# Attention probabilities divided before they are turned, values stationary in column halves

## What was changed

VectorE multiplies the exponentials of a batch by the reciprocal of their sums before they are turned (`shared`). The values are now the stationary operand: 64 columns for each group, written to the lower or upper half of the partitions of one bank, while the turned probabilities of 4 heads (512 columns, a strided view) stream. The result has the head dimension in partitions and tokens in columns, so that the output projection takes it after one copy by ScalarE (`attended`), and the two `catT` jobs of attention are gone. One `pv` job covers both groups of a query tile; there are two instead of four, and both lie at other places in the list. The first half of the output weights is loaded in two pieces, in the order of rows that the new layout wants. On VectorE the first batch is scaled ahead of the scores of the second batch and of the second gate.

```diff
--- before.py
+++ after.py
@@ -138,7 +138,8 @@
 
 
         kpad = lnp[:, 0, :].rearrange("p (g o n) -> p g o n", g=NG, o=2)
-        cat = lncat[:, 2 * D:2 * D + TT * D].rearrange("p (t n) -> p t n", t=TT)
+        attT = lncat[:, 2 * D:3 * D].rearrange("p (k n) -> p k n", n=TOK)
+        rec = lncat[:, 3 * D:4 * D].rearrange("p (t n) -> p t n", t=TT)
         mixa = sb("mixa", [P, 4 * NH * TOK])
         qhT = mixa[:, 0:1024]
         ih = mixa[:, 3072:4096].rearrange("p (t n) -> p t n", t=TT)
...
@@ -238,10 +239,10 @@
         STEPS = [("hT", t, i) for t in range(TT) for i in range(2)]
         STEPS += two_of("qa") + [("proj", "kv", 0)] + two_of("zf0") + two("score", 0) + two("score", 1)
         STEPS += two_of("zf1") + two("pT", 0) + two("score", 2)
-        STEPS += [("proj", "qh", 0), ("pv", 0, 0), ("proj", "qh", 1)] + two("pT", 1) + two("score", 3)
-        STEPS += [("proj", "ih", 0), ("pv", 1, 0), ("proj", "ih", 1)] + two("pT", 2) + two("kpT", 0)
-        STEPS += [("proj", "zg", 0), ("pv", 2, 0)] + two("kpT", 1) + two("aT", 0) + two("aT", 1) + two("pT", 3)
-        STEPS += [("proj", "zg", 1), ("pv", 3, 0), ("kv", 0, 0), ("kv", 1, 0), ("catT", 0, 0), ("catT", 1, 0)]
+        STEPS += two_of("qh") + two("pT", 1) + two("score", 3)
+        STEPS += [("proj", "ih", 0), ("pv", 0, 0), ("proj", "ih", 1)] + two("pT", 2) + two("kpT", 0)
+        STEPS += [("proj", "zg", 0)] + two("kpT", 1) + two("aT", 0) + two("aT", 1) + two("pT", 3)
+        STEPS += [("proj", "zg", 1), ("pv", 1, 0), ("kv", 0, 0), ("kv", 1, 0)]
         STEPS += [("kv", 0, 1), ("kv", 1, 1), ("mix", 1, (0, 0)), ("kv", 0, 2), ("kv", 1, 2), ("mix", 1, (0, 1))]
         STEPS += [("o", 0, 0), ("mix", 0, (0, 0)), ("mix", 0, (0, 1)), ("catT", 2, 0), ("o", 1, 0)]
         STEPS += [("mix", 0, (1, 0)), ("catT", 3, 0), ("mix", 0, (1, 1)), ("mix", 1, (1, 0)), ("mix", 1, (1, 1))]
@@ -327,11 +328,14 @@
             sp.wait_ge(s["proj_done"], 8)
             sp.wait_ge(s["bup_split"], 7)
             sp.dma_start(bup, bsplit).then_inc(s["bup_in"], 16)
-            for i in range(2):
-                sp.wait_ge(s["proj_done"], len(UNITS) - 3 + 2 * i)
-                sp.dma_start(wbuf[:, 1 + i, :].rearrange("p (k n) -> p k n", k=4),
-                             w_out_v[:, 4 * i:4 * i + 4, :]).then_inc(s["wout_in"], 16)
-            sp.wait_ge(s["attn_cat"], len(BATCH))
+            sp.wait_ge(s["proj_done"], len(UNITS) - 3)
+            for g in range(NG):
+                sp.dma_start(wbuf[g * DH:(g + 1) * DH, 1, :].rearrange("p (k n) -> p k n", k=QPG),
+                             w_out[0][g * QPG * DH:(g + 1) * QPG * DH, :].rearrange("(k p) n -> p k n", p=DH)).then_inc(s["wout_in"], 16)
+            sp.wait_ge(s["proj_done"], len(UNITS) - 1)
+            sp.dma_start(wbuf[:, 2, :].rearrange("p (k n) -> p k n", k=4), w_out_v[:, 4:8, :]).then_inc(s["wout_in"], 16)
+            for t in range(TT):
+                job_is_read(sp, ("pv", t, 0))
             sp.dma_start(lnp[:, 0, :], ln1_g[0].partition_broadcast(P)).then_inc(s["ln1_in"], 16)
             sp.dma_start(lnp[:, 1, :], ln1_b[0].partition_broadcast(P)).then_inc(s["ln1_in"], 16)
 
@@ -501,11 +505,17 @@
                 a.activation(es[:, b % 2, :], es[:, b % 2, :], ACT.Exp).then_inc(s["prob_ready"], 1)
 
             def probs_turned(b):
-                if b >= 2:
-                    job_is_done(act, ("pv", b - 2, 0))
+                if b == 2:
+                    job_is_done(act, ("pv", 0, 0))
                 for h in range(2):
                     job_is_done(act, ("pT", b, h))
                     read(a.copy(probT[b % 2][:, h * 512:(h + 1) * 512], job_bank(("pT", b, h))[:, :]), ("pT", b, h))
+
+            def attended(t):
+
+                job_is_done(act, ("pv", t, 0))
+                read(a.copy(attT[:, :, t * P:(t + 1) * P],
+                            job_bank(("pv", t, 0))[:, :].rearrange("p (k n) -> p k n", k=QPG)), ("pv", t, 0))
 
             def k_turned(d):
 
@@ -532,21 +542,16 @@
             probs(2)
             probs_turned(1)
             exps(1)
+            attended(0)
             probs(3)
             probs_turned(2)
             k_turned(0)
             k_turned(1)
             probs_turned(3)
+            attended(1)
             sig_out(0)
             sig_out(1)
 
-            def cat_turned(i):
-                job_is_done(act, ("catT", i, 0))
-                read(a.copy(hT[:, 2 * i:2 * i + 2, :].rearrange("p k n -> p (k n)"), job_bank(("catT", i, 0))[:, :]),
-                     ("catT", i, 0))
-
-            cat_turned(0)
-            cat_turned(1)
             preload(ACT.Sqrt)
             for t in range(TT):
 
@@ -754,19 +759,14 @@
                 link(v.tensor_tensor(es[:, b % 2, :], sink[:, g * QPG:(g + 1) * QPG], mx[:, :], ALU.subtract))
                 v.tensor_scalar(nm[:, b % 2, :], mx[:, :], -1.0, None, ALU.mult).then_inc(s["mx_ready"], 1)
 
-            def mixed(b):
-                t, g = BATCH[b]
+            def shared(b):
+
                 dve.wait_ge(s["prob_ready"], b + 1)
                 link(v.tensor_tensor(den[:, b % 2, :], den[:, b % 2, :], es[:, b % 2, :], ALU.add))
                 link(v.reciprocal(rden[:, b % 2, :], den[:, b % 2, :]))
-                job_is_done(dve, ("pv", b, 0))
-                w = slice(g * QPG * DH, (g + 1) * QPG * DH)
-                tick(v.tensor_tensor(cat[:, t, w].rearrange("p (j n) -> p j n", j=QPG),
-                                     job_bank(("pv", b, 0))[:, 0:QPG * DH].rearrange("p (j n) -> p j n", j=QPG),
-                                     rden[:, b % 2, :].unsqueeze(2).broadcast_to([P, QPG, DH]), ALU.mult))
-                settle()
-                dve.sem_inc(s["attn_cat"], 1)
-                dve.sem_inc(job_read[J["pv", b, 0] % 4], 1)
+                sc = score[b % 2].rearrange("p (j n) -> p j n", j=QPG)
+                v.tensor_tensor(sc, sc, rden[:, b % 2, :].unsqueeze(2).broadcast_to([P, QPG, TOK]),
+                                ALU.mult).then_inc(s["prob_shared"], 1)
 
             def masked(d):
                 for t in range(TT):
@@ -797,23 +797,23 @@
             gates(0)
             scores(0)
             rescaled(0)
+            shared(0)
             scores(1)
             gates(1)
-            mixed(0)
             scores(2)
             rescaled(1)
+            shared(1)
             q_in()
             scaled(0)
-            mixed(1)
             scores(3)
+            shared(2)
             scaled(1)
             unit_is_done(dve, "ih")
             tick(v.tensor_copy(ih[:, 0, :], proj_bank("ih", 0)[:, :]))
             v.tensor_copy(ih[:, 1, :], proj_bank("ih", 1)[:, :]).then_inc(proj_read[GI["ih"]], 1)
-            mixed(2)
+            shared(3)
             masked(0)
             masked(1)
-            mixed(3)
             dve.wait_ge(s["bup_in"], 16)
             states(0, 0)
             states(1, 0)
@@ -832,7 +832,7 @@
                 link(v.reciprocal(rr[:, t, :], rr[:, t, :]))
                 for h in range(NH):
                     tick(v.scalar_tensor_tensor(
-                        out=cat[:, t, HQ * DH + h * P:HQ * DH + (h + 1) * P],
+                        out=rec[:, t, h * P:(h + 1) * P],
                         in0=job_bank(("o", t, 0))[:, h * P:(h + 1) * P],
                         scalar=rr[:, t, h:h + 1], in1=gz[:, t, h * P:(h + 1) * P], op0=ALU.mult, op1=ALU.mult))
                 settle()
@@ -1060,12 +1060,15 @@
 
                 if part_ == 0 and n == 0:
                     pe.wait_ge(proj_read[GI["zg" if t == 0 else "ih"]], 1)
-                    pe.wait_ge(s["wout_in"], 32)
+                    pe.wait_ge(s["wout_in"], 48)
                 if n == 0:
-                    for i in ((0, 1), (2 + t,))[part_]:
-                        job_is_read(pe, ("catT", i, 0))
+                    if part_ == 0:
+                        for i in range(TT):
+                            job_is_read(pe, ("pv", i, 0))
+                    else:
+                        job_is_read(pe, ("catT", 2 + t, 0))
                 for k in range(4 * part_, 4 * part_ + 4):
-                    ins = mm(bank[4 + 2 * t + n][:, :], hT[:, k, t * P:(t + 1) * P],
+                    ins = mm(bank[4 + 2 * t + n][:, :], (attT if part_ == 0 else hT)[:, k, t * P:(t + 1) * P],
                              wbuf[:, 1 + k // 4, (k % 4) * D + n * 512:(k % 4) * D + (n + 1) * 512],
                              start=(k == 0), stop=(k == KT - 1))
                 if part_ == 1:
@@ -1160,12 +1163,8 @@
                     pe.wait_ge(s["x1_ready"], 2 * d + i + 1)
                     ins = turn(b, X, [(d, 4 * i + k) for k in range(4)])
                 elif kind == "catT":
-                    if d < 2:
-                        pe.wait_ge(s["attn_cat"], len(BATCH))
-                        ins = turn(b, cat, [(t, 2 * d + k) for k in range(2) for t in range(TT)])
-                    else:
-                        pe.wait_ge(s["rec_cat"], d - 1)
```

(23 more changed lines are left out.)

## What the kernel has to compute

```python
def windowed_gqa(q, k, v, sink):        # 8 query heads in 2 groups, head dimension 64
    ...
    sink_l = sink.astype(jnp.float32).reshape(g, r)[None, :, :, None, None, None]
    m = jnp.maximum(jnp.max(scores, axis=-1, keepdims=True), sink_l)
    e = jnp.exp(scores - m)
    p = e / (jnp.sum(e, axis=-1, keepdims=True) + jnp.exp(sink_l - m))
    out = jnp.einsum('bgrnqk,bnkgd->bnqgrd', p.astype(vb.dtype), vb)
    return out.reshape(b, s, N_Q_HEADS * ATTN_HEAD_DIM)

def hybrid_mixer(h, w_in, sink, lb, norm_g, w_out):
    ...
    return jnp.concatenate([attn.astype(h.dtype), rec], axis=-1) @ w_out
```

## The kernel as it stood

| | |
|---|---|
| time, median of 3 | 1114.07 us (1113.56 to 1114.4) |
| the profiled execution | 1114.36 us, its span 1112.0 us |
| TensorE matmuls busy | 1046.2 us (94%) |
| VectorE busy | 233.2 us (21%) |
| ScalarE busy | 174.4 us (16%) |
| mean granted TensorE clock | 0.994 |
| chain that ended last | PE 65%, DMA 25%, DVE 7% |
| read from HBM | 426.02 MB |

### Profiler output for the unedited kernel

One profiled execution on the slowest core, in us unless ns is written; L12 is line 12 of the kernel. 1 busy time (PEld: TensorE's weight loads), 2 busy tenths in 40 slices (PEclk: granted clock), 3 DMA queues, 4 the chain that ended last, 5 costly groups with the idle time before them and its releaser, 6 DMA issues.

```text
span 1112.0 us, 12603 instructions
## 1 busy us (share of the span) xinstructions
PE 1046.2 (94%) x5143; PEld 452.0 (41%) x5143; DVE 233.2 (21%) x650; ACT 174.4 (16%) x353; POOL 23.8 (2%) x31
## 2 busy tenths in 40 slices
PE   7999999999999999999999999999998999999995
PEld 6888756333333333333333333333333333333333
DVE  5167435211111111111111111111111111110114
ACT  2163212111111111111111111111111111110111
POOL 2500000000000000000000000000000000000000
PEclk8999999999999999999999999999999999999998
DMA  9731688999999999999999999999999999999993
GB/s 321 207 103 76 240 342 337 391 418 429 427 428 426 427 429 426 430 426 429 427 427 428 428 428 426 430 426 430 427 428 428 426 428 427 429 427 428 428 428 141
DMA packets 45919, 428.33 MB, mean 385 GB/s; under 512 B 4976, under 2 KB 18320, under 8 KB 21200
## 3 DMA queue, kind: packets, MB, share of 16 engines
q1 hardware_dynamic: 44336, 427.18, 92.2%
q10 hardware_dynamic: 1536, 0.43, 0.2%
HBM read 426.02 MB, written 1.05 MB: 384 GB/s over the span
## 4 chain that ended last, share of the span: by engine, by line
PE 65%; DMA 25%; DVE 7%; issue 2%; ACT 0%; DVEq 0%; SPq 0%; ACTq 0%
PE bank L1292 26%; DMA ring<-in_w_up_dram 17%; PE bank L1348 16%; PE bank L1040 8%; PE bank L1247 4%; DMA mixa<-in_w_up_dram 4%; DMA lncat<-in_w_up_dram 4%; PE bank L1068 3%; DVE wbuf L971 2%; PE bank L1333 2%; DVE wbuf L966 2%; PE bank L1255 2%; DVE wbuf L975 1%; DVE wbuf L965 1%; PE bank L1303 1%
## 5 line engine op out<-in xcount | busy, mean ns | idle before, releaser
L1292 PE MATMUL bank<-ring,wbuf 128*64 128x512 f32 x1280 | 285.5, 593 | 9.7 <-DMA ring<-in_w_up_dram 9.6
L1292 PEld LDWEIGHTS bank<-ring,wbuf 128*64 128x64 f32 x1280 | 90.3, 137 | 187.9 <-issue 161.6
L1348 PE MATMUL bank<-ring,wbuf 128*64 128x512 f32 x640 | 145.0, 595 | 0.0
L589 ACT ACTIVATE wbuf<-wbuf 128x256 f32<-128x256 f32 x64 | 26.6, 416 | 480.2 <-DVE wbuf L965 480.2
L956 DVE TENSOR_SCALAR hT<-iota_s,hT 128x64 f32<-128x64 f32 x62 | 12.9, 251 | 409.9 <-PE bank L1292 409.9
L965 DVE TENSOR_SCALAR wbuf<-bank 128x256 f32<-128x256 f32 x64 | 26.9, 420 | 337.7 <-PE bank L1292 337.7
L1292 PE MATMUL bank<-wbuf 128*64 128x512 f32 x384 | 88.7, 593 | 0.1
L1348 PEld LDWEIGHTS bank<-ring,wbuf 128*64 128x64 f32 x640 | 44.5, 137 | 82.0 <-issue 79.6
L1262 PE MATMUL bank<-wbuf,putT 64*128 64x512 f32 x264 | 65.6, 615 | 0.7 <-ACT wbuf L599 0.7
L1040 PE MATMUL bank<-hT,wbuf 128*128 128x256 f32 x272 | 62.4, 391 | 2.4 <-ACT hT L460 2.4
L1247 PE MATMUL bank<-X,hT 128*64 128x512 f32 x256 | 62.0, 605 | 0.1
(11 more groups left out here) (238 smaller groups left out, 747.0 us busy)
## 6 DMA issues: line engine op xcount, KB each, us to landing
ring<-in_w_up_dram SPq DMA_DIRECT2D x80, 2048.0 KB, 31.2
ring<-in_w_down_dram SPq DMA_DIRECT2D x40, 2048.0 KB, 31.0
wbuf<-in_w_up_dram SPq DMA_DIRECT2D x24, 2048.0 KB, 30.9
mixa<-in_w_up_dram SPq DMA_DIRECT2D x12, 2048.0 KB, 32.7
lncat<-in_w_up_dram SPq DMA_DIRECT2D x12, 2048.0 KB, 31.9
wbuf<-in_w_down_dram SPq DMA_DIRECT2D x12, 2048.0 KB, 32.7
wbuf<-in_w_in_dram SPq DMA_DIRECT2D x13, 1024.0 KB, 8.8
mixa<-in_w_down_dram SPq DMA_DIRECT2D x6, 2048.0 KB, 32.5
```

The lines of the kernel that those rows point to most:

```text
L589: a.activation(sig[:, w], glu[:, w], ACT.Sigmoid, scale=SIG_ALPHA).then_inc(s["sig_ready"], 1)
L1292: ins = mm(bank[n][c * SLOTS:(c + 1) * SLOTS, :], xT[:, k, :], wk[:, o:o + 512], start=(k == 0), stop=(k == KT - 1))
L1348: ins = mm(bank[2][c * SLOTS:(c + 1) * SLOTS, :], actT[:, at:at + SLOTS], wk[:, a * D + c * 512:a * D + (c + 1) * 512], start=(i == 0 and ...
```

## On the chip

The kernel needs nearly the same time, 0.37% less.

The changed kernel takes 1110.3 us (median of 6 runs, 1108.29 to 1111.27) against 1113.6 us for the kernel before beside it (6 runs, 1113.41 to 1114.4). The ratio of the two is 0.9963, 95% interval 0.9953 to 0.9972, so 3.1 to 5.2 us faster. The profiled execution took 1110.73 us, with a span of 1109.0 us and a mean granted clock of 0.992; before it was 1114.36, 1112.0 and 0.994.

The account below looks back on a forecast made before the run. TensorE was taken to bound the stretch between input and output projections; 5.2 us from value products plus 1.4 us from turning and wait gave 6.6 us less, all on the path: 1107.6 us, range 1106.4 to 1110.0.

Parts of the forecast that it names:

- TensorE is the limit there: Between input projections and output projection: waits run from matmul group to matmul group with hardly a gap, so TensorE bounds.
- Value products 5.2 us less: Attention's value products on TensorE: four at 1.73 us (6.92 us) become two, eight matmuls at 0.215 us, about 1.7 us.
- The rival, that the strided view streams slowly: Value products: strided probabilities stream slower; contiguous columns would take 0.9 to 1.2 us per product; no separate chance given.
- Turning and wait 1.4 us less: Before the second state product: the attention output's turning (1.09 us) and 0.42 us idle behind it go, counted as 1.4 us.
- The new scaling is ready in time: VectorE's 1.22 us scaling per batch ends before TensorE turns the probabilities, the second batch by about a microsecond.
- the strongest rival: Attention: turning waits about 1.6 us for scaling in all four batches, eating 6.4 us; 1114.5 us; within 0.2%: chance 0.06.
- The gain reaches the end almost whole: After attention to the kernel's end: expert weights' transfers wait for buffers TensorE frees, so nearly all 6.6 us survives.
- the main term: The value products' saving on TensorE in attention, forecast at 5.2 us of the 6.6 us total.

## Afterwards

### Why the prediction had the way right and the gain too large

The forecast was 6.6 us less, 1107.6 us, with a range of 1106.4 to 1110.0. Measured were 1110.3 us against 1113.6, and 1111.37 against 1114.11 in a second session; the first ratio, 0.9963, puts the kernel at 1109.9 us beside the 1114.07 us it started from. The time is at the upper edge of the range or just past it.

**The main cause.** The kernel is faster because TensorE reaches the output projection 4.83 us earlier, counted from the projection of the values (90.71 us where it was 95.54; 90.70 or 90.71 in all five traces of the changed attention without added work there). Of that 3.12 us come from the value products: with the two turning jobs put back into the changed kernel the stretch took 92.42 us. The other 1.71 us come from the turning and the bank wait behind it.

**TensorE is the limit there.** Right. The chain of waits in the attention of the kernel after is still one matmul group behind the next, and with 22 small matmuls put ahead of the last value product, 4.9 us of added TensorE work, the output projection came 4.91 us later.

**Value products 5.2 us less.** This is the step that failed. Four products at 1.73 us became two at 1.87 us, which saves 3.18 us; the forecast had the two new ones at 1.7 us together. The price per record was close, 0.215 us forecast and 0.234 measured; the number was not. The products have four matmuls each, but the profile has 8 records for each product: a float32 matmul leaves two. (A transpose leaves one: the eight of the turning have 8.) The rate of 12.02 us for 56 was a rate per record and was applied to 8 matmuls, which are 16 records. The right price stood in the trace of the kernel before: the gather for the first expert, four matmuls of the same form, has 8 records there and took 1.87 us. The rival, that the strided view streams slowly, is out: with contiguous columns the product took 1.86 us. The Trainium skill, "FP8 and Floating Point Precision", section "TensorE Precision Notes", says that true FP32 takes 4 passes through the array. As an estimate by that page, 512 columns at 2.4 GHz and 4 passes are 0.85 us for a matmul, so 3.4 us for four, and half of that, 1.7 us, with two column halves side by side. The trace has 1.87 us, a tenth more. It shows the halving too: a record of 512 columns took 0.45 us on the whole array (3.63 us for 8 in the output projection) and 0.215 us on the halves.

**Turning and wait 1.4 us less.** The mechanism was right and the size 0.3 us short: 1.71 us. The turning at 1.09 us and the idle time of 0.42 behind it are 1.51 us, and the forecast counted 1.4 of them without a reason; from 126.92 to 128.44 us it was 1.52. The other 0.2 us was not in the forecast. The two pairs of state products took 1.09 us each up to what followed, and as one group of 32 records they take 1.98.

**The new scaling is ready in time.** Right. The closest case, the second batch, is scaled at 81.6 us and turned at 83.0 us, 1.4 us of slack against "about a microsecond" forecast. No wait of TensorE for the scaling is in the trace, so the strongest rival, in which the turning of the probabilities waits 1.6 us in every batch, did not happen.

**The gain reaches the end almost whole.** Only in part, for two reasons.

The first was not in the forecast. TensorE's granted clock falls to the lower level, 1.2 GHz, near the router's products, where it idles twice for 0.8 us, waiting for a copy and then for the mask. In the profiled run the clock fell behind the first of these idle times and was full again before the second; the granted clock was 0.66 at 165 to 170 us, and from the output projection to the experts it took 57.19 us instead of 55.54, so 1.65 us are given back. Not every run pays: of 11 runs of the changed kernel 6 had a mean clock of 0.992, two 0.993 or 0.994, three 0.995, and none of 29 runs of the kernel before was below 0.993. The mean clock is a weak sign, though: the run with contiguous columns had the low clock at 165 to 170 us (0.66) at a mean of 0.995. In the second session the two at 0.995 had spans of 1106.6 and 1106.8 us, the three at 0.992 had 1109.6 to 1110.1. Filling only the first idle time moved the low clock to the gather behind the second (3.39 us for 1.94); with both filled it was gone from the trace, all five runs were at 0.994, and the median was 1109.64 us against 1111.37. So the idle time in this stretch is what the low clock follows, as far as five runs can show it. Idle time alone does not bring it: the kernel before has the same idle times and no low clock in its trace. The position in time matters as well. With the 4.9 us of work added ahead of it, and with the turning put back, 1.7 us later, the low clock was absent from the trace and no run of ten each had a mean clock of 0.992 (0.993 to 0.996). Why those positions were spared no run shows.

The Trainium skill, "TensorE: Matmul & The Clock Gate", section "What's actually happening", says that the activity monitor runs freely and does not restart with the kernel, so that the change-over moves from run to run. The traces agree for the start of the kernel, where the projection of the values begins anywhere from 33.04 to 34.39 us. By that rule alone the low clock should come at some phase in the kernel before as well, and in 29 runs of it no mean clock fell to 0.992; whether single ones had it at a higher mean stays open.

The second reason is small. TensorE's lead over the kernel before holds within 0.1 us (3.41 to 3.30) through the expert passes up to 710 us, nearly all of 27.8 us. The next pass took 28.2 us where the kernel before had 27.8, and behind it both kernels take about 29.4 us or more, as the weights' transfers set the pace. So part of the lead is lost: 0.4 us of 3.4 in the profiled run, up to 1.1 us in others (from the experts to the end it took 926.9 to 928.0 us in eight traces). The transfers run at 428 GB/s in both kernels; a difference of 0.2% over 500 us would be 1 us, which the rounded rates cannot show. Why the loss differs from run to run stays open.

**The sum.** 6.6 forecast; 1.8 of it was not there, 1.65 was given back by the clock, 0.4 in the experts, and 0.2 was gained ahead of the projection of the values, by chance (its start moved from 33.76 to 34.39 us between two runs of the changed kernel): 6.6 - 1.8 - 1.65 - 0.4 + 0.2 is 3.0 us of span, 1112.0 to 1109.0. That the time came out near the range is owed to the range, which reached 2.4 us above the forecast, and not to the size of the main term.

### What to carry to other kernels

Count records before pricing with a rate per record: take both the rate and the number from groups of the same data type and operation, and check the number on a known group (here 64 records for 32 matmuls in the old value products). Making both head groups one job, with the head dimension in partitions, paid twice: fewer products, and no turning of the result. After a gain ahead of a stretch in which TensorE idles, read the granted clock of that stretch over several runs, since a median can hide two levels, and a mean clock over the whole run the low stretch. Here small matmuls in both idle times kept the clock up at a cost of 0.03 us in the traced run (55.57 us for 55.54 from the output projection to the experts); in one of them they only moved its fall.

### What the runs showed of the hardware

The clock's change-over near the start differs between launches of nearly the same program. The stretches 15 to 20 us of the kernel with the turning put back and of the second run of the changed kernel, in this order (the third number from the right is the granted clock):

```profile
15.00:20.00 5.00, 5.00 (x18) 4.11 (x18) 1.65 (x5) 0.52 (x3) 0.00 (x0) 0.72 1.11 346
```

```profile
15.00:20.00 5.00, 5.00 (x13) 4.00 (x12) 1.66 (x5) 0.53 (x3) 0.00 (x0) 0.50 1.11 347
```

Granted clocks of 0.72 and 0.50 for the same work; the projection's first 80 records took 19.19 and 20.52 us. This 1.3 us, together with the 1.65 us near the router, is about the 3 us between the two levels of the changed kernel, as an estimate: no run at the faster level has a trace. The distance between two marks inside the trace, from the values' projection to the output projection, agreed to 0.01 us over five traces of the changed attention and is worth more than spans here.

Two further facts. The lower level came behind idle times of no more than 0.82 us (0.82 ahead of the router's first product; with that one filled, 0.78 ahead of the mask products), in some runs and positions and not in others. And a moving operand read as four pieces of 128 float32 columns costs TensorE the same as 512 contiguous ones (1.87 and 1.86 us for 8 records).
